# Loading the compression weights and the first four token tiles during the first stage

**Profile.** One profiled execution on the slowest core, in us unless ns is written; L12 is line 12 of the kernel. 1 busy time (PEld: TensorE's weight loads), 2 busy tenths in 40 slices (PEclk: granted clock), 3 DMA queues, 4 the chain that ended last, 5 costly groups with the idle time before them and its releaser, 6 DMA issues. The chain is left out here.

```text
span 2982.1 us, 46381 instructions; the slowest of 8 cores (2949.5 to 2982.1 us)
## 1 busy us (share of the span) xinstructions
PE 2527.0 (85%) x13652; PEld 1125.8 (38%) x13652; DVE 1267.9 (43%) x2820; ACT 1705.3 (57%) x2499; POOL 165.8 (6%) x168
## 2 busy tenths in 40 slices
PE   6388888886588389999999999999887687999998
PEld 2144344444254134343443443444333243333333
DVE  1255555553577341221312322333345444665665
ACT  0355555554012379999999999999887322111111
POOL 0100000001010100000000000000000010121110
PEclk8688888888688699999999999999999799999999
DMA  5999889993675210101001000000003061121202
GB/s 156 193 197 183 178 185 185 188 185 77 195 220 141 45 27 1 27 1 27 18 8 25 16 8 23 21 21 19 18 16 103 11 184 38 43 66 48 57 1 114
DMA packets 284612, 243.72 MB, mean 82 GB/s; under 512 B 208498, under 2 KB 241778, under 8 KB 284051
## 3 DMA queue, kind: packets, MB, share of 16 engines
q1 hardware_dynamic: 266420, 197.60, 28.7%
q0 software_dynamic: 17952, 43.15, 6.2%
HBM read 194.34 MB, written 25.45 MB: 74 GB/s over the span
## 5 line engine op out<-in xcount | busy, mean ns | idle before, releaser
L1720 ACT ACTIVATE PT<-bk 128x1024 bf16<-128x1024 f32 x1168 | 1137.5, 1024 | 150.3 <-PE bk L1588 93.0
L1588 PE MATMUL bk<-MQ,KTx 128*128 128x512 bf16 x2176 | 652.8, 380 | 24.9 <-DVE MQ L1815 16.1
L1607 PE MATMUL bk<-PT,Vreg 128*128 128x512 bf16 x2176 | 642.0, 379 | 12.4 <-DVE osb L1758 10.2
L514 PE MATMUL bk<-Wkv,xT 128*128 128x512 bf16 (+1 forms) x1024 | 249.6, 397 | 119.1 <-DMA xT<-xn 64.5
L1607 PEld LDWEIGHTS bk<-PT,Vreg 128*128 128x128 bf16 x2176 | 207.9, 97 | 283.5 <-issue 43.5
L2023 ACT ACTIVATE rst<-bk 128x512 f32<-128x512 f32 x128 | 76.3, 597 | 408.9 <-PE bk L1972 380.7
L1588 PEld LDWEIGHTS bk<-MQ,KTx 128*128 128x128 bf16 x2176 | 163.0, 97 | 259.9 <-issue 208.8
L1987 PE MATMUL bk<-W2b,hid 128*128 128x512 bf16 x1024 | 241.7, 378 | 21.3 <-DVE KTx L2093 18.7
L1774 DVE TENSOR_SCALAR rsc<-bk 128x1 f32<-128x1 f32 x128 | 20.0, 156 | 546.2 <-PE bk L1630 546.1
L2093 DVE TENSOR_TENSOR KTx<-bk,KTx 128x512 f32<-128x512 f32 x256 | 176.1, 691 | 81.1 <-PE bk L1987 63.4
L514 PEld LDWEIGHTS bk<-Wkv,xT 128*128 128x128 bf16 x1024 | 106.7, 110 | 227.9 <-issue 172.6
(11 more groups left out here) (214 smaller groups left out, 2785.6 us busy)
## 6 DMA issues: line engine op xcount, KB each, us to landing
Woutb<-xr SPq DMA_DIRECT2D x128, 512.0 KB, 5.3
wring<-w_ada POOLq DMA_DIRECT2D x16, 1024.0 KB, 8.0
Vreg<-w_ff SPq DMA_DIRECT2D x32, 512.0 KB, 3.4
KTx<-xr SPq DMA_DIRECT2D x16, 512.0 KB, 6.0
out<-KTx SPq DMA_DIRECT2D x16, 512.0 KB, 2.7
Woutb<-w_ada SPq DMA_DIRECT2D x2, 2048.0 KB, 15.4
wst<-w_ada SPq DMA_DIRECT2D x2, 2048.0 KB, 19.1
xt_scr<-xT SPq DMA_DIRECT2D x16, 256.0 KB, 5.2
```

The costliest lines, as they stand in the source:

```text
L514: e.matmul(o, lhsT=xT[q % 2][:, k, c0:c0 + 128], rhs=m.Wkv[:, k, 256:256 + n], start=(k == 0), stop=False)
L1588: mm = e.matmul(o, lhsT=lk, rhs=MQ[p][g][:, s_ // 16, :], start=True, stop=(mk is None))
L1607: mm = e.matmul(OB[g], lhsT=lv, rhs=PT[n % NPT][:, g * 512:(g + 1) * 512], start=(idx == 0), stop=(idx == nb - 1))
L1720: e.activation(out=PT[n % NPT][:], in_=SC[n % 2][:], func=AF.Exp).then_inc(a_e, 1)
```

**Timings so far.**

| | us |
|---|---|
| median of 3 runs | 2987.85 |
| lowest, highest run | 2976.91, 3055.27 |
| profiled execution | 2983.12 |
| its span, slowest core (core 6) | 2982.1 |
| spans of all cores | 2949.5 to 2982.1 |

**Task.**

```
mod = c @ w_ada[l] + b_ada[l]
sh1, sc1, ga1, sh2, sc2, ga2 = split(mod, 6)
h = rms_norm(x, norm1_g[l]) * (1.0 + sc1) + sh1
proj = h @ w_in                      # kc, vc, ksl, vsl, kw, vw are 6 x 128 of its columns
def compress_blocks(kv, pos_emb, w1, b1, w2, b2):   # blocks of 32 tokens, stride 16
    flat = (kv[:, idx] + pos_emb[:, None, :]) ...   # (n_cmp, 2 heads, 32 * 64)
    return gelu(flat @ w1 + b1) @ w2 + b2
k_cmp = rms_norm(compress_blocks(kc, *cmp_k), kc_gain);  v_cmp = compress_blocks(vc, *cmp_v)
```

**Change tried.** The buffers W1c, W2c and posT are allocated before stage_prep and loaded by its GpSimd queue once the fourth block of w_ada has landed. That block gets a buffer of its own; two others and wkv now lie in the memory of the keys (KT), which is first written in stage_kv. The first buffer, free after the first eight matmuls (p_mod of 1), receives the first four token tiles. The first matmul waits for the conditioning column alone (d_cond) instead of for all constants. Some semaphores are merged: p_modc and p_bc into p_mod and p_b, v_modc and v_col into v_mod, d_w2 into d_w1, g_vw1 into g_one. Nothing that is computed changes.

```diff
--- before.py
+++ after.py
@@ -244,6 +244,11 @@
                 m.Wkv = sb("Wkv", [128, 8, 768], BF16, st)
                 m.brow2 = sb("brow2", [33, 512], BF16, st)
                 m.bcol = sb("bcol", [128, 2], F32, st)
+                m.W1c = [sb("W1c%d" % kv, [128, 32, 256], BF16, st) for kv in range(2)]
+                m.W2c = sb("W2c", [128, 2, 2, 64], BF16, st)
+                m.posT = sb("posT", [64, 2, 32], BF16, st)
+                m.d_x = [sem("kv_d_x%d" % j) for j in range(4)]
+                m.d_w1 = sem("kv_d_w1")
                 with ExitStack() as st2:
                     stage_prep(nc, m, st2, sb, sem)
                 nc.all_engine_barrier()
@@ -295,29 +300,34 @@
     cols, modcol, ones, banks = m.cols, m.modcol, m.ones, m.banks
     modrow = sb("modrow1", [1, 2048], F32, st)
     badar = sb("badar1", [1, 2048], F32, st)
-    wst = [m.early.rearrange("p (k n) -> p k n", k=8)] + [sb("wst%d" % j, [128, 8, 512], F32, st)[:] for j in (1, 2)]
-    wkv = sb("wkv", [128, 8, 768], F32, st)
+    kt0, kt1 = m.KT[0][:].bitcast(F32), m.KT[1][:].bitcast(F32)
+    wst = [m.early, kt0[:, 0:4096], kt0[:, 4096:8192], sb("wst3", [128, 4096], F32, st)[:]]
+    wst = [w.rearrange("p (k n) -> p k n", k=8) for w in wst]
+    wkv = kt1[:, 0:6144].rearrange("p (k n) -> p k n", k=8)
     sh33 = sb("sh33", [128, 8, 33], F32, st)
     brow = sb("brow_kv", [33, 768], F32, st)
     wada_v = m.wada.rearrange("(k p) n -> p k n", p=128)
     d_const, d_wst, d_wkv = sem("pr_d_const"), [sem("pr_d_wst%d" % j) for j in range(4)], sem("pr_d_wkv")
+    d_cond = sem("pr_d_cond")
     g_set, p_mod, v_mod = sem("pr_g_set"), sem("pr_p_mod"), sem("pr_v_mod")
-    p_modc, v_modc, v_col, v_sh = sem("pr_p_modc"), sem("pr_v_modc"), sem("pr_v_col"), sem("pr_v_sh")
-    p_b, v_b, p_bc = sem("pr_p_b"), sem("pr_v_b"), sem("pr_p_bc")
+    v_sh = sem("pr_v_sh")
+    p_b, v_b = sem("pr_p_b"), sem("pr_v_b")
 
     def sp(e):
-        e.dma_start(out=cols[:, 0:8], in_=m.ccol_d[:, :]).then_inc(d_const, 16)
+        e.dma_start(out=cols[:, 0:8], in_=m.ccol_d[:, :]).then_inc(d_cond, 16)
         for n in range(4):
             if n == 3:
-                e.dma_start(out=wkv[:], in_=m.w_in[:, 1024:1792].rearrange("(k p) n -> p k n", p=128)).then_inc(d_wkv, 16)
-                e.wait_ge(p_mod, 1)
-            e.dma_start(out=wst[n % 3], in_=wada_v[:, :, n * 512:(n + 1) * 512]).then_inc(d_wst[n], 16)
+                e.dma_start(out=wkv, in_=m.w_in[:, 1024:1792].rearrange("(k p) n -> p k n", p=128)).then_inc(d_wkv, 16)
+            e.dma_start(out=wst[n], in_=wada_v[:, :, n * 512:(n + 1) * 512]).then_inc(d_wst[n], 16)
             if n == 0:
                 e.dma_start(out=m.ident[:], in_=m.ident_d[:, :]).then_inc(d_const, 16)
                 e.dma_start(out=cols[:, 8:16], in_=m.g1c_d[:, :]).then_inc(d_const, 16)
                 e.dma_start(out=cols[:, 16:24], in_=m.g2c_d[:, :]).then_inc(d_const, 16)
                 e.dma_start(out=cols[:, 40:56], in_=m.smallc_d[:, :]).then_inc(d_const, 16)
                 e.dma_start(out=badar[:], in_=m.bada[:, 0:2048]).then_inc(d_const, 16)
+        e.wait_ge(p_mod, 1)
+        for s in range(4):
+            e.dma_start(out=m.early[:, s * D:(s + 1) * D], in_=m.xr[s * 128:(s + 1) * 128, :]).then_inc(m.d_x[s], 16)
 
     def pool(e):
         e.memset(ones[:], 1.0).then_inc(g_set, 1)
@@ -325,19 +335,25 @@
         e.memset(m.epsc[:], EPS)
         e.memset(sh33[:], 0.0).then_inc(g_set, 1)
         e.memset(m.brow2[:], 0.0).then_inc(g_set, 1)
+        e.wait_ge(d_wst[3], 16)
+        for kv in range(2):
+            for h in range(2):
+                e.dma_start(out=m.W1c[kv][h * 64:(h + 1) * 64], in_=m.w1_d[kv][:, :, :]).then_inc(m.d_w1, 16)
+        e.dma_start(out=m.W2c[:], in_=m.w2_d[:, :, :, :]).then_inc(m.d_w1, 16)
+        e.dma_start(out=m.posT[:], in_=m.pos_d[:, :, :]).then_inc(m.d_w1, 16)
 
     def pe(e):
-        e.wait_ge(d_const, 96)
+        e.wait_ge(d_cond, 16)
         e.wait_ge(g_set, 1)
         for n in range(4):
             e.wait_ge(d_wst[n], 16)
             for k in range(8):
-                mm = e.matmul(banks[n][0:1, :], lhsT=cols[:, k:k + 1], rhs=wst[n % 3][:, k, :], start=(k == 0), stop=(k == 7))
+                mm = e.matmul(banks[n][0:1, :], lhsT=cols[:, k:k + 1], rhs=wst[n][:, k, :], start=(k == 0), stop=(k == 7))
             mm.then_inc(p_mod, 1)
         e.wait_ge(v_mod, 4)
         for j in range(16):
             mm = e.matmul(banks[4][:, j:j + 1], lhsT=modrow[0:1, j * 128:(j + 1) * 128], rhs=ones[0:1, 0:1], start=True, stop=True)
-        mm.then_inc(p_modc, 1)
+        mm.then_inc(p_mod, 1)
         e.wait_ge(v_sh, 2)
         e.wait_ge(d_wkv, 16)
         for h in range(2):
@@ -349,25 +365,26 @@
         e.wait_ge(v_b, 2)
         for j in range(2):
             mm = e.matmul(banks[7][:, j:j + 1], lhsT=brow[0:1, j * 128:(j + 1) * 128], rhs=ones[0:1, 0:1], start=True, stop=True)
-        mm.then_inc(p_bc, 1)
+        mm.then_inc(p_b, 1)
 
     def dve(e):
-        e.wait_ge(d_const, 96)
+        e.wait_ge(d_cond, 16)
+        e.wait_ge(d_const, 80)
         e.tensor_copy(out=m.identb[:], in_=m.ident[:])
         e.tensor_scalar(out=cols[:, 56:57], in0=cols[:, 43:44], scalar1=0.125, scalar2=None, op0=ALU.mult)
         for n in range(4):
             e.wait_ge(p_mod, n + 1)
             e.tensor_tensor(out=modrow[0:1, n * 512:(n + 1) * 512], in0=banks[n][0:1, :], in1=badar[0:1, n * 512:(n + 1) * 512],
                             op=ALU.add).then_inc(v_mod, 1)
-        e.wait_ge(p_modc, 1)
-        e.tensor_copy(out=modcol[:, 0:16], in_=banks[4][:, 0:16]).then_inc(v_modc, 1)
-        e.wait_ge(v_modc, 1)
+        e.wait_ge(p_mod, 5)
+        e.tensor_copy(out=modcol[:, 0:16], in_=banks[4][:, 0:16]).then_inc(v_mod, 1)
+        e.wait_ge(v_mod, 5)
         e.scalar_tensor_tensor(out=cols[:, 24:32], in0=modcol[:, 8:16], scalar=1.0, in1=cols[:, 8:16], op0=ALU.add,
-                               op1=ALU.mult).then_inc(v_col, 1)
+                               op1=ALU.mult).then_inc(v_mod, 1)
         e.wait_ge(g_set, 2)
         for j in (0, 32):
             e.tensor_copy(out=sh33[:, :, j], in_=modcol[:, 0:8]).then_inc(v_sh, 1)
-        e.wait_ge(v_col, 1)
+        e.wait_ge(v_mod, 6)
         e.wait_ge(d_wkv, 16)
         for k in range(8):
             e.tensor_scalar(out=m.Wkv[:, k, :], in0=wkv[:, k, :], scalar1=cols[:, 24 + k:25 + k], scalar2=None, op0=ALU.mult)
@@ -380,7 +397,7 @@
         e.tensor_copy(out=m.brow2[:], in_=brow[:, 256:768]).then_inc(v_b, 1)
         e.wait_ge(v_b, 3)
         e.tensor_tensor(out=m.brow2[32:33, :], in0=brow[32:33, 256:768], in1=m.brow2[32:33, :], op=ALU.subtract)
-        e.wait_ge(p_bc, 1)
+        e.wait_ge(p_b, 3)
         e.tensor_copy(out=m.bcol[:], in_=banks[7][:, 0:2])
 
     sp(nc.sync)
@@ -404,10 +421,8 @@
     kn = [sb("kn%d" % j, [128, 2, 128], F32, st) for j in range(2)]
     kwst = [sb("kwst%d" % j, [128, 128 + 384 * j], BF16, st) for j in range(2)]
     vwst = [sb("vwst%d" % j, [128, 1 + 3 * j, 2, 66], BF16, st) for j in range(2)]
-    W1c = [sb("W1c%d" % kv, [128, 32, 256], BF16, st) for kv in range(2)]
-    W2c = sb("W2c", [128, 2, 2, 64], BF16, st)
+    W1c, W2c, posT = m.W1c, m.W2c, m.posT
     B2c = sb("B2c", [128, 128], F32, st)
-    posT = sb("posT", [64, 2, 32], BF16, st)
     cT = [[sb("cT%d_%d" % (kv, b), [128, 16, 129], BF16, st) for b in range(2)] for kv in range(2)]
     spill = sb("spill", [128, 2, 16], BF16, st)
     xjunk = sb("xjunk", [128, 1024], BF16, st)
@@ -415,9 +430,9 @@
     ctok = sb("ctok", [128, 2, 2, 64], F32, st)
     ckn = sb("ckn", [128, 2, 64], F32, st)
     cst = sb("cst", [128, 3, 2], F32, st)
-    d_x, d_sv = [sem("kv_d_x%d" % j) for j in range(NX)], [sem("kv_d_sv0"), sem("kv_d_sv1")]
+    d_x, d_sv = m.d_x, [sem("kv_d_sv0"), sem("kv_d_sv1")]
     d_kw, d_vw = [sem("kv_d_kw0"), sem("kv_d_kw1")], [sem("kv_d_vw0"), sem("kv_d_vw1")]
-    d_w1, d_w2, d_ov = sem("kv_d_w1"), sem("kv_d_w2"), sem("kv_d_ov")
+    d_w1, d_ov = m.d_w1, sem("kv_d_ov")
 
     a_xs, a_xr, v_xr, v_xn = sem("kv_a_xs"), sem("kv_a_xr"), sem("kv_v_xr"), sem("kv_v_xn")
     d_t = [sem("kv_d_t%d" % j) for j in range(3)]
@@ -429,7 +444,7 @@
 
     p_pos, v_pos, p_hid, a_hid, p_ctok = sem("kv_p_pos"), sem("kv_v_pos"), sem("kv_p_hid"), sem("kv_a_hid"), sem("kv_p_ctok")
     v_c, a_crt, p_ckt, a_kc, g_vc = sem("kv_v_c"), sem("kv_a_crt"), sem("kv_p_ckt"), sem("kv_a_kc"), sem("kv_g_vc")
-    g_zero, g_one, g_vw1 = sem("kv_g_zero"), sem("kv_g_one"), sem("kv_g_vw1")
+    g_zero, g_one = sem("kv_g_zero"), sem("kv_g_one")
     CSTEPS = 6
 
     def window(s):
@@ -488,7 +503,7 @@
         for s in range(NT + 6):
             if 0 <= s - NX < NT:
                 sp_turn(e, s - NX)
-            if s < NT:
+            if NX <= s < NT:
                 e.dma_start(out=xs[s % NX], in_=m.xr[s * 128:(s + 1) * 128, :]).then_inc(d_x[s % NX], 16)
             if s == 4:
```

(12 more changed lines are left out.)

**Outcome.** The kernel now needs 0.83% less time.

| | before | after |
|---|---|---|
| runs | 9 | 9 |
| lowest, highest, us | 2976.91, 3055.27 | 2957.16, 3039.43 |
| median of all, us | 2987.85 | 3002.49 |
| runs compared, us | 2976.9 to 2991.9 | 2957.2, 2957.3, 2959.0, 2962.7 |

Ratio 0.9917, 95% interval 0.9895 to 0.9939: 0.8% faster, inside 2%. On 2984 us (the mean of the six runs compared before), 0.9917 is 25 us.

What follows compares the result with a forecast made beforehand. The prediction held the projection stage's start bound by colliding token and weight transfers, not arithmetic; first matmul 26 to 29 us earlier, first stage 0 to 2; 29 us off 2983 and 2988 gave about 2957 us, range 2938 to 2978.

Steps and rivals of the forecast that it cites:

- What bounds the start: Start of the projection stage: token and weight transfers collide, transposes queue behind the weights; TensorE idled 39.7 us before its first matmul.
- Room in the first stage: From 44 to 77 us, DMA queues almost empty: 2 MB of tokens and 4 MB of weights should land by 77 us.
- The gain of 0 to 2 us: First stage: small gain because the fourth weight block no longer waits for a buffer, though still queued behind 9 MB.
- First projection matmul: Projection stage's start: first transpose out near 81.6 us, 5.3 us transfer, matmul near 87 to 90 us against 116.25.
- The following tiles are paced by the engines, so the shift passes to the end: Rest of the projection stage: engines set the pace, a barrier closes it, so the earlier start reaches the end; 29 us taken.
- The way to the other side: Early transfers delay the fourth block, cast loads run past 77 us, projection stage gives the head start back: about 2995 us.
- The other half: First stage: early token and weight transfers share bandwidth with the fourth weight block, making it 7 us later.

**Why the prediction was right, and which step of it failed.**

**Main cause.** The kernel is 0.8% faster (ratio 0.9917, 0.9895 to 0.9939) because 4 MB of compression weights moved from the projection stage, whose DMA engines are nearly full (busy share 0.92 from 200 to 600 us on core 6 before), into the first stage, whose DMA engines stood almost empty from 44 to 77 us. Moving the weights alone made the median core 21.7 us shorter, the full change 20.1 us; moving the tokens alone gave 3.6 us, with a ratio of 0.9986 (0.9953 to 1.0018) that cannot be told from nothing. Both partial kernels keep the other edits (a buffer for the fourth block, the earlier first matmul, the merged semaphores), so what these bring lies within the 3.6 us too. It is the stage that counts and not the place in it: with the weights loaded at the start of the projection stage, after eight tiles, or in 16 pieces, the last of the projection matmuls started at 700 to 705 us; with the weights in the first stage, at 681 to 685 us (medians of the cores, one profile of each kernel, two of the full change).

**What bounds the start: right.** The prediction said that the transfers of tokens and weights collide and the transposes queue behind them. With the weights back in their old place and the tokens early, the first transpose left at 82.59 us and its matmul started at 108.84 us; with the weights gone the same transfer took 3.3 us. The two queues of the trace before (core 6, 87 to 99 us, while both had work) show how the engines were shared:

```profile
q0 software_dynamic: 117, 1.61, 82.1%
q1 hardware_dynamic: 118, 0.47, 15.2%
```

(packets, MB, share of 16 engines; q0 carries the weights, q1 the tokens and transposes.) Each queue moved as many packets as the other, but those of the weights held 14 KB each and those of the other queue 4 KB, so the weights took 82% of the engines' time. With the tokens early only the transposes were left beside the weights, and they fared worse: from 90 to 100 us (core 3) 122 packets of weights moved 1.51 MB and 120 packets of the other queue 0.03 MB, in 2.1% of the engines' time. Alone, in the changed kernel, that queue moved 1067 packets from 82.7 to 86.0 us. The Trainium skill, "DMA: Bandwidth & Descriptors", Queues, rings and completion order, says that each DMA engine serves the rows it has work for in turn, a packet at a time. The equal counts of packets (117 and 118, 122 and 120) agree with it. No run changed this sharing alone, so that it caused the whole delay is inferred from the counts.

**Room in the first stage: right.** The prediction gave the weights 32 us, and they took 28 us (core 1 of the changed kernel: the last load landed 28.1 us after its request), ending before the stage did. The fourth block, which the early tokens might have held up, began 1.0 and 1.5 us later in two profiles (medians 44.6 and 45.1 us, 43.6 us before). The clock fell in the wait for it, as foreseen: 0.67 of full speed from 40 to 60 us, 0.75 before. The gain of 0 to 2 us that the prediction allowed the first stage did not show: its last matmul came at 74.1 and 76.6 us in two profiles, 74.8 us before (medians of the cores).

**First projection matmul: right in the mechanism, with two terms off that nearly cancel.** The prediction put it at 87 to 90 us, 26 to 29 us earlier; it came at 86.1 us instead of 113.0 us (medians), 27 us earlier. The terms on the path were those it named: table load, square, root, scale, transpose. The transpose left at 82.70 us and not at 81.6 us, and took 3.3 us and not 5.3 us; the 5.3 us was the median of three transposes, one of which was itself held up for 29.7 us. The tokens' part of the gain is 2 us: with the tokens requested only at 77.5 us the first matmul came at 88.3 us.

**"The following tiles are paced by the engines, so the shift passes to the end": the step that failed.** If the engines alone set the pace, any head start would be kept. With the weights merely delayed until eight tiles were normalised, the first matmul came at 87.1 us, 26 us early, and the projections then took 614.3 us instead of 593.0 us: everything but 2.3 us was given back, ratio 1.0018. With the same bytes in 16 pieces they took 611.2 us. So the stage has no room for 4 MB in its DMA queues, and the shift reached the end only because the bytes had left the stage. Later in the stage the engines count for more, as the prediction had it: from 200 to 712 us in the kernel before (core 6) TensorE waited 49.8 us for VectorE's normalised keys and 14.4 us for transposes. In size the term was 29 us, and 25 us were measured (ratio, slowest core), 20 us at the last matmul (685.3 against 705.1 us) and 20.1 us over the median span. Part of the 29 us was that it was read on core 6, whose first matmul at 116.25 us was the latest of the eight (median 113.0). Whether the stage gave back any of the 27 us is open: the profile used here says 7 us, but in the changed kernel's other profile four cores with a granted clock of 0.92 to 0.93, as before, took 591.4 to 595.7 us for the projections, which is no more than before.

**How near the number came.** Predicted about 2957 us, measured 2959 us (mean of the four runs compared). Some of that closeness is luck: 29 us were taken off 2983 and 2988 us, where the mean before was 2984 us and the gain 25 us.

**The way to the other side: half right.** The prediction feared that a stage at a DMA share near 0.9 would give the head start back, at about 2995 us. That mechanism is real, and it is what the kernel with delayed weights shows; it did not strike here because the weights landed before the stage opened. The other half, bandwidth taken from the fourth weight block, was feared to cost 7 us and showed at most 1.5 us.

**What to carry to other kernels.**

Before moving or delaying a load, read the DMA busy share where it stands and where it would go: here a load of 4 MB in a stage with nearly full DMA queues cost about the same wherever it was put in that stage, and however it was cut, and it cost nothing that showed in a stage that left the queues idle. An idle gap at a stage's start may look like latency that a later request would cure; delay the suspect as an experiment and see whether the stage's end moves, not whether its start does. And when two transfers are moved together, move each alone: here one of them carried the gain. Look also at the size of their packets: beside the weights' packets of 14 KB, the queue with the shorter ones got 2 to 15% of the engines' time here.

**What the runs showed of the hardware.**

The rate in GB/s says little of how full the DMA engines are. The casting weights' loads (f32 to bf16, from the GpSimd queue) had the engines almost to themselves on core 1 of the changed kernel from 50 to 72 us:

```profile
DMA packets 266, 3.54 MB, mean 161 GB/s; under 512 B 49, under 2 KB 49, under 8 KB 50
...
q0 software_dynamic: 263, 3.52, 98.3%
```

They filled 98.3% of the engines' time at 161 GB/s, where plain f32 loads on the same core filled 1.00 at 309 GB/s (20 to 40 us): about half the counted rate. Likewise the projection stage runs at a DMA share of 0.92 with only 183 GB/s (200 to 600 us, core 6 of the kernel before). A stage that shows 180 GB/s beside the 309 of the plain loads is not 60% full.

While the casting loads were in flight, one issue on SyncE (a transpose or a 64 KB load) held that queue for 13.3 to 13.7 us (three traces), where the others in the lines shown from the projection stage took 1.3 to 4.9 us; the requests behind it, tokens included, were late as well. In the kernel before the next token load was requested only at 99.95 us for that reason.
